# Linear attention with one stream of projections and 32x32 joins, and a second ring slot refilled in quarters

**Profile.** How to read it: one execution, slowest core, us unless ns; L and a number is a source line. 1 busy time by engine, 2 the same in 40 slices (tenths; PEclk the granted TensorE clock), 3 DMA queues, 4 the chain that set the end, 5 groups by cost and what they waited for, 6 DMA issues and landing times.

```text
span 1710.5 us, 20164 instructions
## 1 busy us (share of the span) xinstructions
PE 1671.8 (98%) x7384; PEld 803.2 (47%) x7384; DVE 711.7 (42%) x1562; ACT 450.1 (26%) x686; POOL 136.8 (8%) x190
## 2 busy tenths in 40 slices
PE   8999999999999999998999999999999999999998
PEld 4555566644334434343355564555344343434343
DVE  6778555514334334342333113356243343434241
ACT  6666133312001010101034616652110101001020
POOL 0035610000000000000000101100000000000000
PEclk9999999999999999999999999999999999999999
DMA  9122332387999999999991011049899999999951
GB/s 293 53 85 61 98 87 74 112 347 258 424 426 426 427 427 426 428 428 426 421 355 50 1 54 53 1 198 372 351 428 426 426 428 426 427 428 428 425 218 44
DMA packets 90218, 481.59 MB, mean 282 GB/s; under 512 B 22816, under 2 KB 40096, under 8 KB 63136
## 3 DMA queue, kind: packets, MB, share of 16 engines
q1 hardware_dynamic: 85536, 472.16, 68.2%
q0 software_dynamic: 4608, 8.40, 1.4%
HBM read 476.86 MB, written 12.06 MB: 286 GB/s over the span
## 4 chain that ended last, share of the span: by engine, by line
PE 63%; DMA 10%; SPq 2%; DVE 1%; ACT 1%; issue 0%; POOL 0%; POOLq 0%; DVEq 0%
PE bank L2269 20%; PE bank L2306 11%; DMA ring<-in_w 9%; PE bank L2778 6%; PE bank L2251 6%; PE bank L1584 5%; PE bank L1422 2%; SPq L2567 2%; PE bank L1459 2%; PE bank L2148 1%; PE bank L1837 1%; PE bank L1594 1%; PE bank L372 1%; PE bank L1462 1%; PE bank L2280 1%; PE bank L1610 0%
## 5 line engine op out<-in xcount | busy, mean ns | idle before, releaser
L2269 PE MATMUL bank<-ring,xT 128*64 128x512 f32 x2040 | 459.9, 597 | 15.4 <-DMA ring<-in_w 14.0
L2200 DVE TENSOR_TENSOR H<-H,bank 128x512 f32<-128x512 f32 x240 | 154.0, 683 | 290.1 <-PE bank L2251 290.1
L2269 PEld LDWEIGHTS bank<-ring,xT 128*64 128x64 f32 x2040 | 139.8, 136 | 278.4 <-issue 259.8
L2306 PE MATMUL bank<-ring,sg 128*64 128x512 f32 x1008 | 223.4, 595 | 1.1 <-DMA ring<-in_w 0.6
L2306 PEld LDWEIGHTS bank<-ring,sg 128*64 128x64 f32 x1008 | 70.4, 137 | 130.4 <-issue 124.5
L771 PE MATMUL bank<-ring,ring 128*128 128x512 f32 x256 | 129.1, 600 | 0.0
L2778 PE MATMUL bank<-ring,ring 128*128 128x512 f32 x256 | 110.5, 592 | 0.0
L2360 ACT ACTIVATE sg<-bank 128x512 f32<-128x512 f32 x32 | 19.1, 597 | 342.5 <-PE bank L2280 342.5
L2251 PE MATMUL bank<-high,Sb 128*128 128x512 f32 x240 | 106.8, 445 | 0.0
L2190 DVE SCALAR_TENSOR_TENSOR low<-bank,weight_now,high 128x512 fp32r<-128x512 f32 x60 | 45.1, 751 | 135.5 <-ACT high L2371 132.4
L734 PE MATMUL bank<-ring,ring 128*128 128x512 f32 x224 | 98.4, 592 | 0.0
(11 more groups left out here) (359 smaller groups left out, 1997.2 us busy)
## 6 DMA issues: line engine op xcount, KB each, us to landing
ring<-in_w SPq DMA_DIRECT2D x174, 2048.0 KB, 27.7
ring<-in_w SPq DMA_DIRECT2D x18, 1024.0 KB, 38.4
ring<-in_w_heads SPq DMA_DIRECT2D x15, 1024.0 KB, 5.1
ring<-in_w SPq DMA_DIRECT2D x18, 512.0 KB, 7.9
ring<-in_w_ple_gate SPq DMA_DIRECT2D x4, 2048.0 KB, 24.7
ring<-in_w SPq DMA_DIRECT2D x4, 1536.0 KB, 8.7
ring<-in_w_kv SPq DMA_DIRECT2D x3, 2048.0 KB, 19.9
ring<-in_b_w_q SPq DMA_DIRECT2D x3, 2048.0 KB, 19.7
```

What stands on the lines that cost most here:

```text
L2200: dve.tensor_tensor(out, out, k.bank[6 + j % 2][:, :], ALU.add).then_inc(s.added, 1)
L2269: last = pe.matmul(out[e * SLOTS:(e + 1) * SLOTS, :], k.xT[:, at, e * SLOTS:(e + 1) * SLOTS], rows, start=(at == 0), stop=(at == DC - 1))
L2306: last = pe.matmul(k.bank[2 + n][e * SLOTS:(e + 1) * SLOTS, :], k.hT[:, c, e * SLOTS:(e + 1) * SLOTS], w[:, e, :], start=(c == 0), stop=(c ...
```

**Timings so far.**

| | us |
|---|---|
| median of 3 executions | 1713.57 (1712.71 to 1714.84) |
| the profiled execution, its own time | 1712.28 |
| its span on the core | 1710.5 |
| PE busy | 1671.8 (98%) |
| DVE busy | 711.7 (42%) |
| ACT busy | 450.1 (26%) |

**Reference program.**

```python
def chunk_gated_delta_rule(q, k, v, beta, g_log):
    ...                                        # here in chunks; g = cumsum of g_log
    decay = jnp.exp(jnp.where(causal, g[..., :, None] - g[..., None, :], -jnp.inf))
    a = jnp.where(strict, beta[..., :, None] * kk * decay, 0.0) + jnp.eye(DN_CHUNK)
    rhs = jnp.concatenate([beta[..., None] * v, (beta * jnp.exp(g))[..., None] * k], axis=-1)
    sol = lax.linalg.triangular_solve(a, rhs, left_side=True, lower=True, unit_diagonal=True)
    ...
    def step(state, xs):
        u = u_tc - w_c @ state
        o = qg_c @ state + attn_c @ u
        state = jnp.exp(gl_c) * state + kd_c.T @ u
        return state, o

def gated_deltanet(xn, w_in, conv_w, a_log, dt_bias, o_norm, w_out):
    proj = xn @ w_in                           # q, k, v, gate z: 1024 columns each
    qkv = jax.nn.silu(causal_depthwise_conv(qkv, conv_w))
    ...
    o = rms_norm(o, o_norm) * jax.nn.silu(z)
    return o @ w_out

def block_mlp(args):                           # for each block of tokens of one expert
    hdn = jax.nn.silu(xb @ w1[e]) * (xb @ w3[e])
    return hdn @ w2[e]
```

**Change tried.**

1. All 7 `values_gates` generators and `early_units` are chained to one stream that all heads draw from. A head's last `take` is 2 in heads 0 to 6, so what head 0 draws more than 16 is drawn ahead of need.
2. The first join works on the two 32x32 blocks below the diagonal alone, taken straight from L; the second on L's 64x64 block. The mask, `tokens`, the tile C, their semaphore, the host array `join` and its load go away. VectorE's copy and subtraction of the first join become two each, of 32 partitions.
3. In a head's order on TensorE, the first X now stands ahead of the wait for the values and their transposes, and the squares of the head before stand behind the first Y and a projection, ahead of the second X.
4. Slot 1 of the experts' ring is refilled in quarters too, with three more counts of `s.quarter`.

The diff, cut to its core:

```diff
-JOINS = LEVELS - FIRST_LEVEL
+JOINS = LEVELS - BLOCK.bit_length() + 1
...
-    sides = ((slice(0, P), slice(0, P)), (low, high))
+    upper = [(slice(2 * n * BLOCK, (2 * n + 1) * BLOCK), slice((2 * n + 1) * BLOCK, (2 * n + 2) * BLOCK)) for n in range(2)]
+
+    def small_join(a, n, t=None):
+
+        if t is None:
+            return a[:, 0:NT * P // 2].rearrange("p (t n b) -> p t n b", t=NT, n=2)[:, :, n, :]
+        at = t * P // 2 + n * BLOCK
+        return a[:, at:at + BLOCK]
...
-                pe.wait_ge(s.sil_v, h + 1)
...
+                pe.wait_ge(s.inverse[h % 2], 32 * (h // 2 + 1))
+                pe.wait_ge(s.L, h + 1)
+                for t in range(NT):
+                    for n, (to, of) in enumerate(upper):
+                        last = pe.matmul(small_join(bank[3][to, :], n, t), k.L[of, h, t, to], V[of, t, of],
+                                         start=True, stop=True)
+                last.then_inc(s.X, 1)
+                take(rest, 1)
+                pe.wait_ge(s.sil_v, h + 1)
                 for t in range(NT):
                     last = pe.transpose(tile(bank[6], t), tile(k.vz[:, h % 2, 0, :], t), k.ident)
                 last.then_inc(s.v_turned, 1)
...
+                pe.wait_ge(s.Xs, JOINS * h + 1)
+                for t in range(NT):
+                    for n, (to, _) in enumerate(upper):
+                        last = pe.matmul(small_join(bank[4][to, :], n, t), T[to, t, to], small_join(k.X[to, :], n, t),
                                          start=True, stop=True)
...
+                last.then_inc(s.Y, 1)
+                take(rest, 1)
+                if h:
+                    squares_of(h - 1)
+                pe.wait_ge(s.Vs, JOINS * h + 1)
...
                 output(NT - 1).then_inc(s.o, 1)
-                take(rest, DC)
+                take(rest, 2 if h < HEADS - 1 else DC)
...
-            for h in range(HEADS - 1):
-                recur(h, values_gates(h + 1))
-            rest = early_units()
-            recur(HEADS - 1, rest)
+            rest = itertools.chain(*(values_gates(h + 1) for h in range(HEADS - 1)), early_units())
+            for h in range(HEADS):
+                recur(h, rest)
...
             def recur(h):
                 T, V = k.T[:, h % 2, :, :], k.V[:, h % 2, :, :]
...
+                dve.wait_ge(s.X, JOINS * h + 1)
+                for n, (to, _) in enumerate(upper):
+                    last = dve.tensor_copy(small_join(k.X[to, :], n), small_join(bank[3][to, :], n))
+                last.then_inc(s.Xs, 1)
+                if h:
+                    low_output(h - 1)
+                dve.wait_ge(s.v_turned, h + 1)
...
+                decayed_keys(h)
+                dve.wait_ge(s.Y, JOINS * h + 1)
+                for n, (to, of) in enumerate(upper):
+                    last = dve.tensor_tensor(V[to, :, of], V[to, :, of], small_join(bank[4][to, :], n), ALU.subtract)
+                last.then_inc(s.Vs, 1)
...
                     remainder(h, t + 1)
                     if t and h + 1 < HEADS:
                         conv_v(h + 1, range(2 * t - 2, 2 * t))
-                if h + 1 < HEADS:
-                    tokens(h + 1)
...
-                pe.wait_ge(s.refilled, 16 * (QUARTERS - 1))
+                pe.wait_ge(s.refilled, 16 * 2 * (QUARTERS - 1))
...
-        expert_up(pe, k, 0, 1, memory, k.bank[0], s.h1, arrived, first_part=first_part)
+        expert_up(pe, k, 0, 1, memory, k.bank[0], s.h1, arrived, s.quarter if first else None, first_part=first_part)
...
-        if m == 4:
+        if m in (4, 5):
             slot = piece_slot(1, m)[0]
             for n in range(QUARTERS):
                 if n < QUARTERS - 1:
-                    sp.wait_ge(s.quarter, n + 1)
+                    sp.wait_ge(s.quarter, slot * (QUARTERS - 1) + n + 1)
                 else:
-                    sp.wait_ge(*ended(s, 0))
+                    sp.wait_ge(*ended(s, slot))
...
-    load_expert_pair(k, layer, 1, load_of(None, 1, (5,)))
```

More of the change, by code:

```diff
@@ L12 @@
 from concourse import mybir
+import itertools
 import numpy as np
@@ L849, in recur @@
                 last.then_inc(s.v_turned, 1)
[L850 to L858, removed]
-                                         start=True, stop=True)
[L860 to L875, removed]
@@ new lines, in recur @@
+                for t in range(NT):
+                    last = pe.matmul(joined(bank[3][low, :], LEVELS - 1, t), k.L[high, h, t, low],
+                                     odd_columns(V[high], LEVELS - 1, t), start=True, stop=True)
+                last.then_inc(s.X, 1)
+                for t in range(NT):
+                    last = pe.transpose(bank[5][low, t * P // 2:(t + 1) * P // 2], V[low, t, low], k.ident[low, low])
+                last.then_inc(s.Z, 1)
+                take(rest, 1)
@@ L876, in recur @@
+                pe.wait_ge(s.Xs, JOINS * h + 2)
+                pe.wait_ge(s.Ts, h + 1)
+                for t in range(NT):
+                    last = pe.matmul(joined(bank[4][low, :], LEVELS - 1, t), T[low, t, low],
+                                     joined(k.X[low, :], LEVELS - 1, t), start=True, stop=True)
+                last.then_inc(s.Y, 1)
+                take(rest, 1)
                 pe.wait_ge(s.tok, 2 * h + 2)
@@ L942, in _ @@
             keep_busy(pe, k, bank[OUT_BANKS[0]])
-            R.free[2], R.free[4] = (s.tok, 2 * HEADS), (s.C, JOINS * HEADS)
+            R.free[2], R.free[4] = (s.tok, 2 * HEADS), (s.X, JOINS * HEADS)
             R.free[3] = R.free[5] = (s.o, HEADS)
@@ L1025, in low_output @@
                 low_square(dve, k, k.osq[:, :], 0).then_inc(s.olow, 1)
[L1027 to L1037, removed]
             def decayed_keys(h):
@@ new lines, in recur @@
+                for n, (to, _) in enumerate(upper):
[4 more added lines that the diff above has]
+                dve.wait_ge(s.v_turned, h + 1)
+                dve.tensor_tensor(k.vb[:, :, :], four(bank[6][:, :]), bcast(head_of(k.beta, h), 2, P),
+                                  ALU.mult).then_inc(s.tok, 1)
+                decayed_keys(h)
@@ new lines, in recur @@
+                dve.wait_ge(s.Y, JOINS * h + 1)
+                for n, (to, of) in enumerate(upper):
+                    last = dve.tensor_tensor(V[to, :, of], V[to, :, of], small_join(bank[4][to, :], n), ALU.subtract)
+                last.then_inc(s.Vs, 1)
+                dve.wait_ge(s.X, JOINS * h + 2)
+                dve.tensor_copy(k.X[low, :], bank[3][low, 0:NT * P // 2]).then_inc(s.Xs, 1)
+                dve.wait_ge(s.Z, h + 1)
+                dve.tensor_copy(T[low, :, low], bank[5][low, 0:NT * P // 2].rearrange("p (t n) -> p t n", t=NT)).then_inc(s.Ts, 1)
@@ L1081, in recur @@
+                dve.wait_ge(s.Y, JOINS * h + 2)
+                dve.wait_ge(s.Vs, JOINS * h + 1)
+                odd = all_odd_columns(V[low], LEVELS - 1)
+                dve.tensor_tensor(odd, odd, joined(bank[4][low, :], LEVELS - 1), ALU.subtract).then_inc(s.Vs, 1)
                 if h:
@@ L2968, in host_constants @@
     return np.concatenate([np.asarray(t[n], np.float32) for n, _ in CONSTS + TRIANGLES], axis=1)
[L2971 to L2976, removed]
 def build(nc, t, out):
@@ L3305 @@
     data["consts"] = host_constants()
-    data["join"] = host_join()
     arrays, aps = {}, {}
```

10 lines of the change are left out of this document (3 added, 7 removed).

**Effect.** Slower: a run takes 0.64% more time than it did.

| | before | after |
|---|---|---|
| median of 5 runs each (us) | 1713.57 (1712.71 to 1716.64) | 1725.65 (1722.86 to 1727.76) |
| profiled execution, its own time (us) | 1712.3 | 1726.43 |
| its span (us) | 1710.5 | 1724.6 |

The ratio is 1.0064, with a 95% interval of 1.005 to 1.0078: slower, by 12.1 us in the medians and by 14.1 us between the two profiled executions. The forecast was 1725.5 us, from rival A, the pause. The time came out as forecast, but not all of its terms did.

A forecast was written before the change was run, and what follows sets the result against it. PE was taken to bound the delta stage, DMA transfers the expert stage. Terms: 1712.3 + 14.8 - 1.6 - 0.6 - 0.7 = 1724.2 us profiled, plus 1.3 us to a median of 1725.5; range 1719 to 1735.

The forecast's parts named there:

- rival A: PE pauses 2.1 us in seven heads: 1725.5 us, ends 1721.5 and 1736; chance 0.86, with 0.10 for tiles issued singly.
- the pause: At the third kS of heads 0 to 6, PE waits 2.11 us for DVE's last convolution taps: +14.8 us.
- holes of heads 0 and 1: PE's idle time in heads 0 and 1, filled by the products carried over: -1.6 us.
- joins in 32x32 form: Sixteen join products on PE at 0.78 us in place of 0.82: -0.6 us, ends -3.8 and +9.3.
- quarters: Slot 1's loads in the expert stage start earlier, in quarters: -0.7 us, ends 0 and -1.5.
- Rival B: Bank 0 is free by the third kS, so no pause comes: 1710.7 us, faster; chance 0.09.
- the alternating row: Profile row for 128x32 weights on alternating column tiles, 36 ns each: 0.58 us for a join's 16 small instructions.
- Rival C: Each pause is one tap shorter and a join product takes 0.5 us: 1714.9 us, no change; chance 0.05.
- The tiling modes: In the joins, mode changes draining TensorE would give +9.3 us, different tiles running in parallel -3.8 us.
- The tight place: Second join waits for DVE's two small subtractions: 3.3 us against 3.5 on PE; costed at 0, otherwise 2.4 us.
- What shifts as a whole: Everything behind the delta stage moves with it, nothing absorbing the delay; experts' first product some 12 us later than 419.90.

The follow-up runs named there:

- experiment 2: Changed kernel with DVE's four taps of the next head's convolution a tile earlier, behind the remainders of tiles 1 and 2: 1706.58 us, ratio 0.9953.
- experiment 1: Changed kernel, but head 0 takes no product at its end, so later heads start with 2 products done, not 4: 1708.95 us, ratio 0.9969.
- experiment 3: Changed kernel, but head 2 takes no product at its end, leaving the pause in three heads: 1715.04 us, ratio 1.0002.
- experiment 6: Changed kernel with two unread 128x512 products filling PE's gap at each third kS: 1721.93 us, ratio 1.0044.
- experiment 4: Changed kernel with the single stream undone, each head drawing from its own generator; joins, order and quarters stay: 1710.89 us, ratio 0.998.
- experiment 5: Kernel before with only the single stream and the take of 2; mask, old joins and one load for slot 1 stay: 1730.53 us, ratio 1.0097.
- experiment 7: The kernel with the taps a tile earlier, with slot 1 refilled in one load instead of quarters: 1705.87 us, ratio 0.9956.
- experiment 8: The kernel with the taps a tile earlier, mask kept as an input: loaded but unread 1706.36 us; not loaded 1707.03 us.

**Why the prediction held, and where its steps failed.**

All terms stand on the two profiled executions, 1712.3 and 1726.43 us; the prices of a pause and of the joins are taken from the period of a head in experiment 2:

| term | predicted (us) | found (us) |
|---|---|---|
| seven pauses | +14.8 | +16.0 |
| clock behind a pause | none | +1.7 |
| holes of heads 0 and 1 | -1.6 | -1.6 |
| second join late in heads 0, 1 | 0 | +1.2 |
| joins in 32x32 form | -0.6 | -5.2 |
| quarters | -0.7 | 0, within the error |
| start of the recursion | 0 | +1.0 |
| expert stages | 0 | +2.2 |
| sum | +11.9 | +15.3, of +14.1 measured |

The right-hand column is 1.2 us too long, and no run places that.

- **The pause: right, and shown.** Place, releaser, heads and length came as forecast, 2.21 us each in place of 2.11: PE resumes 0.15 us behind DVE, not 0.05. With the longer projection behind it a pause costs 2.29 us. Experiment 2 removes it by moving the taps and nothing else, and 19 us go with it; experiments 1 and 3 give a graded loss. Rival B, which needed the taps early or the 17th product one place later, does not hold for the change. Its two conditions are what experiments 2 and 1 bring about, and both then come out on its side, at 1706.6 and 1709.0 us against the 1710.7 that it named.
- **The clock: missed.** The prediction priced a pause at its own length. Behind the first pause PE also ran at half speed for 3.6 us, 1.7 us more in this profile. What it is worth over all runs is open: the 3.7 us of experiment 6 have other terms in them and are not clear of the noise.
- **The joins: the step that failed.** The step was "I take the alternating row [...] 0.58 + 0.20 = 0.78 us", with ends of -3.8 and +9.3 us for the part. The 0.20 for the change of form was right: two projections ahead of the first product take 250.97 - 249.16 = 1.81 us in place of 1.72, and the one behind it 252.30 - 251.34 = 0.96 in place of 0.86, 0.19 us in all. The 0.58 was too much: a product holds PE for 0.37 us, 16 instructions at 23 ns. So it costs 0.56 us in place of 0.82, and two save 0.52 us a head. By the period of a head without pauses the two products and all that goes with them save 0.65 us: 8 x -0.65 = -5.2 us; the rows don't separate the other 0.13 us, which may come from the squares' new place. The part came out below its lower end, which rested on 36 ns an instruction. That row's instructions move 128 columns and these 32, which may be why; no run separates it. Experiments 4 and 5 agree roughly with the size: -3.5 us with 2.4 us of waits at the second join in it, and -4.9 us. Rival C had 0.5 us for a product, but with a shorter pause, which did not come.
- **The tiling modes.** The small instructions start in pairs, one on each place and 5 to 8 ns apart, with a new pair about every 32 ns, while the 64x64 instructions on one place start some 58 ns apart. The change of form costs some 0.1 us on a projection at either side, and the shorter hold outweighs that here. By the Trainium skill, "TensorEngine Tiling (Array Packing)" (Tiling Modes), a change of tiling mode drains TensorE, while different tiles can load weights and multiply in parallel. The trace agrees with both halves, by the figures just given.
- **The tight place: half missed.** It was priced at 0, with 2.4 us at most. In heads 0 and 1 the second join waits 0.44 and 0.79 us for the subtractions, in later heads not at all. Head 0 has no squares of a head before it, so 0.58 us of the 3.5 us that were to cover DVE are not there; the estimate left that out. In head 1 DVE itself is slower, as shown above. Experiment 4 has 2.4 us, the upper end. That upper end is also missing from the 1736 us of rival A, whose text names the late subtractions and whose sum leaves them out.
- **The quarters: mis-sized, if anything.** Experiment 7 can't tell either of the prediction's ends, 0 and -1.5 us, from the other. They are issued early as said, slot 1's first at 436.78, against 424.6 and a shift of 12.0. That they bring anything was not shown.
- **What shifts as a whole: nearly.** The experts' first product came 12.0 us later, as written, but partly by chance: 1.0 us of it arose ahead of the recursion, where the nine kernels with the small joins have the same work. Their first small product starts between 175.60 and 176.97 us, the changed kernel's last of all, so this is spread between executions. The expert stages then took 0.65 and 1.51 us longer. Quarters (experiment 7) and mask (experiment 8) are not the cause. Nor is a later start of the stage: experiment 5 enters the second layer's experts at 1216.60, behind the changed kernel's 1213.54, and takes 449.9 us. All nine kernels with the small joins lie at 450.7 to 451.7 us, both with the old ones at 449.3 and 449.9; whether the joins have to do with it or it is spread stays open, as there is one profile of each kernel.

So rival A won by its mechanism, and the forecast met the median because a gain that was put too small (joins, 4.6 us) and losses that were not seen (clock, second join, start and expert stages, together 6.1 us in the profiled execution) nearly offset each other. That the time fits to 0.2 us is luck.

**What to carry to other kernels.**

When work is drawn in advance from a stream, ask for each place where the extra item falls which buffer it overwrites, and who frees that buffer last; here one convolution step, moved one tile ahead on an engine with time to spare, turned 0.6% slower into 0.45% faster. Price an idle gap on a dense TensorE at its length and a little more (2.29 for 2.21 us here), and look at the granted clock behind it. For a small tile form that no row shows, leave room below the nearest wider form: here it was 23 ns an instruction against 36.

**What the runs showed that was not expected.**

- A wait of 2.04 us between dense products was at times followed by some 3.6 us at about half speed: behind one of the seven pauses in the changed kernel's profile, two of seven with part 1 alone, and none of the four in experiments 1 and 3. With 0.33 us of idle in the same places no stretch of the one profile showed it.
- Sixteen instructions in 32x32 form on two alternating places took 0.37 us, 23 ns each, and cost their neighbours about 0.1 us on either side.
